# A third of one gate product computed in the last attention head instead of the gate stage

**Profiler page.** How to read it: one execution, slowest core, us unless ns; L and a number is a source line. 1 busy time by engine, 2 the same in 40 slices (tenths; PEclk the granted TensorE clock), 3 DMA queues, 4 the chain that set the end, 5 groups by cost and what they waited for, 6 DMA issues and landing times.

```text
span 1697.3 us, 26697 instructions
## 1 busy us (share of the span) xinstructions
PE 1661.5 (98%) x10629; PEld 1567.0 (92%) x10629; DVE 572.4 (34%) x906; ACT 505.6 (30%) x1209; POOL 360.6 (21%) x342
## 2 busy tenths in 40 slices
PE   8999999999999999999999999999999998699999
PEld 7999999999999999999998999898989897599977
DVE  5323233333200000023435353444344443555211
ACT  6111222111211111123434343534343443522200
POOL 3212211212121211233121211212121310422400
PEclk8999999999999999999999999999999999899999
DMA  5111111111121221343233333424242222543433
GB/s 166 38 38 49 37 49 37 37 37 49 43 88 66 80 77 65 90 132 86 66 105 89 98 97 86 109 70 114 73 118 61 77 68 74 160 148 121 152 100 99
DMA packets 208116, 142.16 MB, mean 84 GB/s; under 512 B 8342, under 2 KB 194278, under 8 KB 208028
## 3 DMA queue, kind: packets, MB, share of 16 engines
q1 hardware_dynamic: 208028, 140.94, 28.1%
HBM read 112.98 MB, written 27.93 MB: 83 GB/s over the span
## 4 chain that ended last, share of the span: by engine, by line
PE 94%; ACT 2%; DMA 1%; DVE 1%; issue 1%; POOL 0%; SPq 0%; ACTq 0%; DVEq 0%; POOLq 0%
PE bank_p L70 17%; PE bank_p L71 17%; PE bank_p L72 17%; PE bank_o L1117 5%; PE bank_z L1065 4%; PE bank_z L71 3%; PE bank_z L70 3%; PE bank_z L72 3%; PE bank_s L70 3%; PE bank_s L71 3%; PE bank_s L72 3%; PE bank_o L71 3%; PE bank_o L70 2%; PE bank_o L72 2%; PE bank_t L1106 2%; PE bank_t L1078 2%
## 5 line engine op out<-in xcount | busy, mean ns | idle before, releaser
L70 PE MATMUL bank_p<-x_hi,w_hi 128*128 128x384 f32 (+1 forms) x768 | 262.9, 342 | 0.7 <-ACT c_part L499 0.7
L72 PE MATMUL bank_p<-x_hi,w_lo 128*128 128x384 f32 (+1 forms) x768 | 261.1, 340 | 0.0
L71 PE MATMUL bank_p<-x_lo,w_hi 128*128 128x384 f32 (+1 forms) x768 | 260.8, 340 | 0.0
L153 POOL TENSOR_TENSOR w_lo<-w_raw,w_hi 128x1024 fp32r<-128x1024 f32 x56 | 139.6, 2492 | 550.6 <-ACT w_hi L148 550.6
L70 PE MATMUL bank_p<-wqkv_hi,x_hi 128*128 128x384 f32 (+1 forms) x640 | 218.1, 341 | 0.0
L72 PE MATMUL bank_p<-wqkv_hi,x_lo 128*128 128x384 f32 (+1 forms) x640 | 211.6, 331 | 0.0
L71 PE MATMUL bank_p<-wqkv_lo,x_hi 128*128 128x384 f32 (+1 forms) x640 | 211.4, 330 | 0.0
L70 PEld LDWEIGHTS bank_p<-x_hi,w_hi 128*128 128x128 f32 x768 | 144.8, 189 | 2.7 <-DVE conv_out L634 1.6
L72 PEld LDWEIGHTS bank_p<-x_hi,w_lo 128*128 128x128 f32 x768 | 144.6, 188 | 0.0
L71 PEld LDWEIGHTS bank_p<-x_lo,w_hi 128*128 128x128 f32 x768 | 144.6, 188 | 0.0
L1396 DVE TENSOR_TENSOR_SCAN one_minus_beta<-one_minus_beta 128x1040 f32<-128x1040 f32 (+8 forms) x72 | 118.0, 1639 | 46.0 <-ACT one_minus_beta L1234 46.0
(11 more groups left out here) (281 smaller groups left out, 3335.4 us busy)
## 6 DMA issues: line engine op xcount, KB each, us to landing
w_raw<-in_w_in SPq DMA_DIRECT2D x48, 512.0 KB, 3.8
cache_k_rows<-in_cache_k SPq DMA_DIRECT2D x64, 256.0 KB, 3.7
cache_v_rows<-in_cache_v SPq DMA_DIRECT2D x64, 256.0 KB, 4.6
wqkv_raw<-in_w_in SPq DMA_DIRECT2D x24, 512.0 KB, 5.3
m_part_scratch<-gates_out SPq DMA_DIRECT2D x8, 576.0 KB, 2.8
gate_scratch<-gates_out SPq DMA_DIRECT2D x8, 576.0 KB, 2.8
gate_s<-gate_scratch SPq DMA_DIRECT2D x8, 576.0 KB, 3.8
m_part<-m_part_scratch SPq DMA_DIRECT2D x8, 576.0 KB, 4.8
```

The source lines that it names most:

```text
L70: pe.matmul(out, lh(k), rh(k), start=k == 0, stop=False)
L71: pe.matmul(out, lh(k), rl(k), start=False, stop=False)
L72: mm = pe.matmul(out, ll(k), rh(k), start=False, stop=k == KC - 1)
L153: pool.tensor_tensor(self.lo[:, s, :, :], self.raw[:, s, :, :], self.hi[:, s, :, :].bitcast(F32), ALU.subtract).then_inc(self.lo_ok, 1)
```

**Timings so far.**

| what | value |
|---|---|
| time, median of three runs | 1700.82 us |
| the three runs | 1700.53 to 1701.08 us |
| span of the profiled execution | 1697.3 us |
| TensorE busy | 1661.5 us, 98% of the span |
| VectorE busy | 572.4 us, 34% |
| ScalarE busy | 505.6 us, 30% |
| GpSimd busy | 360.6 us, 21% |
| memory read and written | 112.98 MB and 27.93 MB |
| a 512 KB weight tile, from issue to landing (median) | 3.8 us |
| chain that ended last | TensorE 94%, ScalarE 2%, every other part 1% or less |

**Computes.**

```python
def merge_out(x, y_c, y_s, g_c, g_s, w_conv_o, w_sb_o, w_o):
    m = (jax.nn.sigmoid(g_c) * jnp.einsum('btc,cd->btd', y_c, w_conv_o)
         + jax.nn.sigmoid(g_s) * jnp.einsum('bte,ed->btd', y_s, w_sb_o))
    return x + jnp.einsum('btd,de->bte', m, w_o)

# y_c = silu(z_c) * (B * causal_depthwise_conv3(C * h))     short-conv branch, 1024 channels
# y_s = silu(z_s) * sum_s A[t,s] v_s                        stick-breaking attention, 8 heads
# A[t,s] = beta[t,s] * prod_{s<j<t} (1 - beta[t,j]),  beta = sigmoid(q.k/sqrt(d))
# g_c, g_s, z_c, z_s, q, k, v, B, C, h: column blocks of norm(x) @ w_in + b_in
```

**Modification.** For the first six of the eight channel blocks, the product of y_c's first chunk (384 tokens) with W_co leaves the gate stage. In its place VectorE copies sigmoid(g_c) of this chunk to the output tile, so m1 in memory holds the gate alone there. The hi and lo halves of y_c's first chunk are stored in a new scratch tensor of 2 x 128 x 8 x 384 numbers at the start of the gate stage. In the last head they are loaded into the tiles that held W_qkv's halves; the W_co tile of each block is loaded and split in the one-slot z weight buffer; slots 1 to 6 each compute one block's product, VectorE multiplies it by the gate loaded from m1, and the result is stored back. The third chunk of the last head's z gate moves from slot 3 to ahead of slot 1, and the loads and splits of the first W_so tiles move later.

```diff
 LIVE_CHUNKS = [(a - META, e - META) for a, e in CHL]
+LATE = 384
+LATE_BLOCKS = 6
+LATE_PAIRS = LATE_BLOCKS // 2
...
         return c.bias[:, bass.ds(i + OFF[name] // P, 1)]
+    def gates_before(i, b, late):
+        if late:
+            return i * 16 + 8 * b
+        return 8 * LATE_BLOCKS + 9 * (2 * i + b - LATE_BLOCKS)
...
         sp.dma_start(d["conv_sample"][0].rearrange("b j c -> (b j) c"), last_rows[2:18, :]).then_inc(stored, 16)
+        sp.wait_ge(yl_ok, 3 * KC)
+        sp.dma_start(d["yc"][0], yh[:, :, 0:LATE].bitcast(F32)).then_inc(yc_stored, 16)
+        sp.dma_start(d["yc"][1], yl[:, :, 0:LATE].bitcast(F32)).then_inc(yc_stored, 16)
         with sp.Fori(0, KC // 2 - 1) as i:
             two_blocks(i, True)
         two_blocks(KC // 2 - 1, False)
+        sp.wait_ge(yc_stored, 32)
         sp.wait_ge(stored, 32)
...
-        def two_blocks(i, first):
+        def two_blocks(i, first, late):
             for j in range(6):
                 b = 2 * i + j // 3
                 wg.ready(pe, i, j)
                 for n, (c0, c1) in enumerate(CHL):
+                    if late and j % 3 == 1 and n == 0:
+                        continue
                     if j % 3 == 0:
                         if first and j == 0 and n == 2:
                             pe.wait_ge(last_out, 1)
                         pe.wait_ge(s_ok, 3 * b + n + 1)
                     elif j % 3 == 1:
-                        if first and j == 1 and n == 0:
+                        if first and j == 1 and n == 1:
                             pe.wait_ge(yl_ok, 3 * KC)
...
-        two_blocks(0, True)
-        with pe.Fori(1, KC // 2) as i:
-            two_blocks(i, False)
+        two_blocks(0, True, True)
+        with pe.Fori(1, LATE_PAIRS) as i:
+            two_blocks(i, False, True)
+        for i in range(LATE_PAIRS, KC // 2):
+            two_blocks(i, False, False)
...
                 for n, (c0, c1) in enumerate(CHL):
-                    hold(act, g_full, 9 * m + n + 1)
+                    hold(act, g_full, g0 + n + 1)
                     act.activation(gate[:, c0 - META:c1 - META], g_banks[n][:, 0:c1 - c0], ACT.Sigmoid,
                                    bias=bias("g_c", m)).then_inc(g_ok, 1)
                 split(2)
-                act.wait_ge(g_full, 9 * m + 6)
+                act.wait_ge(g_full, g0 + 3 + n_co)
                 split(3)
                 if b and not more:
+                    act.wait_ge(yc_stored, 32)
                     first_splits(act)
                 act.wait_ge(s_stored, 16 * m + 16)
                 for n, (c0, c1) in enumerate(CHL):
-                    hold(act, g_full, 9 * m + 6 + n + 1)
+                    hold(act, g_full, g0 + 3 + n_co + n + 1)
                     act.activation(outs[:, 1, c0 - META:c1 - META], g_banks[n][:, 0:c1 - c0], ACT.Sigmoid,
                                    bias=bias("g_s", m)).then_inc(s_ok, 1)
                 split(4)
         act.wait_ge(yl_ok, 3 * KC)
-        with act.Fori(0, KC // 2 - 1) as i:
-            two_blocks(i, True)
-        two_blocks(KC // 2 - 1, False)
+        with act.Fori(0, LATE_PAIRS) as i:
+            two_blocks(i, True, True)
+        for i in range(LATE_PAIRS, KC // 2):
+            two_blocks(i, i + 1 < KC // 2, False)
...
-        with dve.Fori(0, KC) as i:
+        def gated(i, late):
+            g0 = 8 * i if late else 8 * LATE_BLOCKS + 9 * (i - LATE_BLOCKS)
             dve.wait_ge(m_stored, 16 * i + 16)
             for n, (c0, c1) in enumerate(CHL):
-                dve.wait_ge(g_full, 9 * i + 3 + n + 1)
                 dve.wait_ge(g_ok, 3 * i + n + 1)
+                if late and n == 0:
+                    dve.tensor_copy(outs[:, 0, 0:LATE], gate[:, 0:LATE]).then_inc(m_ok, 1)
+                    continue
+                dve.wait_ge(g_full, g0 + (2 if late else 3) + n + 1)
                 dve.tensor_tensor(outs[:, 0, c0 - META:c1 - META], g_banks[n][:, 0:c1 - c0],
                                   gate[:, c0 - META:c1 - META], ALU.mult).then_inc(m_ok, 1)
+        with dve.Fori(0, LATE_BLOCKS) as i:
+            gated(i, True)
+        for i in range(LATE_BLOCKS, KC):
+            gated(i, False)
     def y_c_used(eng):
-        eng.wait_ge(g_full, 9 * (KC - 1) + 6)
+        eng.wait_ge(g_full, gates_before(KC // 2 - 1, 1, False) + 6)
+        eng.wait_ge(yc_stored, 32)
...
     qbd, ot, zs, os = buf.qbd, buf.ot, buf.zs, buf.os
-    y_again = w3[:, :, :].rearrange("p k e -> p (k e)")
+    w3_flat = w3[:, :, :].rearrange("p k e -> p (k e)")
+    y_again = w3_flat[:, 0:2 * LIVE]
+    co_gate = [w3_flat[:, 2 * LIVE + s * LATE:2 * LIVE + (s + 1) * LATE] for s in range(2)]
+    co_cols = d["w_conv_o"][0].rearrange("(k p) (n e) -> p k n e", p=P, e=P)
...
         return FIRST_P + NPROJ * h - 1, c.bank_p[(FIRST_P + par - 1) % 2]
+    def co_bank(b):
+        return proj_bank(HEADS - 1, (HEADS - 1) % 2, 2 + b)
...
+        def load_co(b):
+            wz.load(sp, HEADS + b, 0, co_cols[:, :, bass.ds(b, 1), :])
+            if b >= 2:
+                sp.wait_ge(co_stored[b % 2], 16 * (b // 2))
+            sp.dma_start(co_gate[b % 2], d["m1"][b][:, 0:LATE]).then_inc(co_gate_in[b % 2], 16)
+        def store_co(b):
+            sp.wait_ge(proj_out, co_bank(b)[0] + 1 + 2)
+            sp.dma_start(d["m1"][b][:, 0:LATE], co_gate[b % 2]).then_inc(co_stored[b % 2], 16)
         def head(h, par, pairs, nxt, nxt2):
...
                 load_bias(sp, h + 1)
+            else:
+                sp.wait_ge(proj_ok, FIRST_P + NPROJ * (HEADS - 1) - 1)
+                sp.dma_start(w3h[:, :, :].bitcast(F32), d["yc"][0]).then_inc(yc_in, 16)
+                sp.dma_start(w3l[:, :, :].bitcast(F32), d["yc"][1]).then_inc(yc_in, 16)
+                sp.wait_ge(w3_lo, 4 * HEADS)
             for slot in range(UNITS):
+                if not nxt:
+                    if 2 <= slot < LATE_BLOCKS + 2:
+                        store_co(slot - 2)
+                    if slot < LATE_BLOCKS:
+                        load_co(slot)
                 if slot <= 3:
...
                     if k == 0:
-                        sp.wait_ge(w3_lo, 4 * HEADS)
                         sp.wait_ge(y_stored, 16 * HEADS)
                     if k >= 2:
                         sp.wait_ge(yl_ok, k - 1)
                     sp.dma_start(y_again[:, (k % 2) * LIVE:(k % 2 + 1) * LIVE], d["ys"][k]).then_inc(y_in[k % 2], 16)
-                if slot == UNITS - 4 and not nxt:
-                    sp.wait_ge(proj_ok, FIRST_P + NPROJ * (HEADS - 1))
+                if slot == LATE_BLOCKS + 1 and not nxt:
+                    sp.wait_ge(proj_ok, co_bank(LATE_BLOCKS - 1)[0] + 1)
                     following.first_loads(sp)
...
                 following.weights.start_pool(pool)
-                for k in range(HEADS - 1):
-                    pool.wait_ge(yh_ok, k + 1)
-                    pool.tensor_tensor(c.xl[:, k, 0:LIVE], y_again[:, (k % 2) * LIVE:(k % 2 + 1) * LIVE],
-                                       c.xh[:, k, 0:LIVE].bitcast(F32), ALU.subtract).then_inc(yl_ok, 1)
-                    if k == HEADS - 4:
-                        following.weights.split_lo(pool, 0, 0)
-                        following.weights.split_lo(pool, 0, 1)
+                for slot in range(UNITS):
+                    for k in Y_AGAIN.get(slot, []):
+                        pool.wait_ge(yh_ok, k + 1)
+                        pool.tensor_tensor(c.xl[:, k, 0:LIVE], y_again[:, (k % 2) * LIVE:(k % 2 + 1) * LIVE],
+                                           c.xh[:, k, 0:LIVE].bitcast(F32), ALU.subtract).then_inc(yl_ok, 1)
+                    if slot < LATE_BLOCKS:
+                        wz.split_lo(pool, HEADS + slot, 0)
+                following.weights.split_lo(pool, 0, 0)
+                following.weights.split_lo(pool, 0, 1)
...
             wz.product(pe, 0, bank[:, 0:c1 - c0], x_moving(c, c0, c1), range(KC - 2, KC)).then_inc(proj_ok, 1)
+        def late_product(b):
+            num, bank = co_bank(b)
+            if b == 0:
+                pe.wait_ge(yc_in, 32)
+            wz.ready(pe, HEADS + b, 0)
+            pe.wait_ge(proj_out, num + 1)
+            wz.product(pe, 0, bank[:, 0:LATE], (lambda k: w3h[:, k, :], lambda k: w3l[:, k, :])).then_inc(proj_ok, 1)
...
             cache_scores(h, plan, 1)
-            if nxt:
-                silu_gate(h, 2, z_bank(h, par, 2))
+            silu_gate(h, 2, z_bank(h, par, 2))
             for slot in range(1, UNITS + 1):
...
                     project(h + 1, u, proj_bank(h, par, 2 + u))
-                elif slot == LATE_Z:
-                    silu_gate(h, 2, z_bank(h, par, 2))
+                elif slot <= LATE_BLOCKS:
+                    late_product(slot - 1)
                 weighed = 0
...
             betas(h, par, 0, plan)
-            if nxt:
-                z_sigmoid(h, 2, z_bank(h, par, 2))
+            z_sigmoid(h, 2, z_bank(h, par, 2))
+            if not nxt:
+                wz.split_hi(act, HEADS, 0)
```

(30 more changed lines are left out.)

**Effect.** Run time went up by 0.9%.

The changed kernel takes 1715.39 us, the median of four runs (1714.60 to 1717.17); beside it the kernel before took 1700.67 us. The ratio is 1.009 with a 95% interval of [1.0078, 1.0102]: slower by 0.9%, some 15 us. The span of the profiled execution is 1713.3 us; memory read and written rose to 120.45 MB and 32.25 MB.

What follows compares the result with a forecast made beforehand. TensorE was taken to bound both stages, never resting in the gate stage but waiting in the last head. 1700.8 - 24.9 (gate stage) + 14 (last head) = about 1690 us, range 1678 to 1704.

Steps and rivals of the forecast that it cites:

- The gate stage: Gate stage, where TensorE never rests: taking six products of 4.15 us out shortens it by all of 24.9 us.
- the size of the last head's growth: Last head: grows by 14 us, as about 11 of the 24.9 us of products are hidden and the rest paid.
- TensorE's waits: Last head: the two largest, on VectorE's beta product and ScalarE's copy of turned weights, make 8.0 + 7.2 = 15.2 us.
- 11.6 us a block: Last head, each moved block: load 3.8, splits 1.05 and 2.58, product 4.15 us, if nothing overlaps.
- The other side: Last head: blocks and y_s chunks alternate in one in-order queue, growth 28 us, time 1704; chance of slower 0.21.
- every product at 4.15 us: Time between the ends of two successive 384-column products in the gate stage, also used for products moved to the last head.
- traffic: Last head: added traffic, about 3 MB of y_c first, delays GpSimd's y_s subtractions and ScalarE's y_s wait; no separate size.

**Why the prediction was wrong.**

The prediction gave 1690 us, with 0.69 for faster; the change made the kernel slower, 1715.4 us.

**Main cause.** In the last head the W_co tiles of the moved products and the chunks of y_s that are loaded again for the merge are chained to each other by the fixed order of three engines. SyncE issues a slot's y_s chunk behind the load of its W_co tile, which waits until GpSimd has made the lo half of the tile before; ScalarE and GpSimd take the y_s chunk before the W_co tile. So the fourth block's product waits for the splits of a y_s chunk, those of the fifth and sixth for a y_s transfer of 5.9 and 5.4 us and its splits, and the next transfer starts only after that. Three steps of the head (from one slot's VectorE scan to the next) grew from 7.4, 4.1 and 7.4 us to 16.0, 14.6 and 15.0. Splitting the weight tile ahead of y_s on ScalarE and GpSimd, with nothing else changed, took the kernel from 1715.4 to 1698.1 us, a ratio to the kernel before of 0.9991 [0.9982, 1.0001]. The run swapped both engines at once, so their shares are not known.

**What was right.** The gate stage, with six products taken out, was to give 6 x 4.15 = 24.9 us; the changed kernel is 24.3 us ahead when the last head begins.

**The step that failed: the size of the last head's growth.** The prediction said that this head would grow by 14 us, because about 11 of the 24.9 us of products would fall into TensorE's waits, of which it counted 15.2. It grew by 40.1, which is 26.1 more. Of these the order of the splits is 18.0 (the head takes 107.2 us, and 89.2 with the weight tile split first); the other 8.1 stay with the better order, and are for the most part products that found no wait to hide in. The sum had no term for the new loads and splits: the prediction worked out 11.6 us a block for load, two splits and product, and of this only the product entered the sum. Two readings went wrong.

First, the waits were added up over the whole head, and it was not read where in the head they lie. TensorE's waits in the kernel before, from the scan of slot 0 to that of slot 4, where the first three products went:

```profile
PE bank_t L1078 <- ACT a_turned L1272: 1.9, 2, 1.4
PE bank_z L1065 <- ACT beta L1234: 1.7, 1, 1.7
PE bank_t L1106 <- DVE beta L1400: 0.9, 1, 0.9
```

And from there to the merge:

```profile
PE bank_o L1117 <- ACT a_turned L1272: 7.2, 4, 4.5
PE bank_t L1106 <- DVE beta L1400: 7.2, 3, 3.1
```

Of the 15.2 us counted, 14.4 lie in the second part. In the first there were 4.5 us in all, and blocks 0 to 2 were hidden hardly at all: they cost 4.4, 3.4 and 4.2 us where a product takes 4.15 (the third is the difference of one step, 10.0 us with six blocks moved and 5.7 with two).

Second, half of the late waits exist only because y_s is reloaded there: with the reload left out of the kernel before, they fall from 15.5 to 7.5 us. Products that themselves need ScalarE, GpSimd and SyncE for their weights did not fill these waits in the order chosen; they lengthened them. Blocks 3 to 5 cost 8.6 + 10.4 + 7.7 = 26.7 us for 12.45 us of products. With the weight tile split first they cost 3.0 + 2.8 + 3.2 = 9.0, so some 3.5 us were hidden after all. That head grows by 22.1 us, against 24.2 gained ahead of it, which is about the 2.2 us between 1700.29 and 1698.12, a difference that the interval does not tell from none.

**The other side was named, and priced too low.** As the strongest way to a slower kernel the prediction gave that blocks and y_s chunks alternate in one in-order queue, and put it at 28 us of growth and 1704 us. That queue is one half of the mechanism that came; the opposite order of the splits on ScalarE and GpSimd is the other, and was not named. The 28 us have no terms, so which of them was too small cannot be said. The prediction counted every product at 4.15 us, the length in the gate stage; one product behind such a wait took 7.0 us, because TensorE's clock was low. In the three long steps the granted clock was 0.79, 0.65 and 0.77. The change did not bring the low clock there: in the same steps of the kernel before it was 0.98, 0.50 and 0.60. With the weight tile split first it was 1.00, 1.00 and 0.84.

**Not the cause: traffic, or the blocks as such.** The last head moves 20.91 MB instead of 12.13, yet a y_s chunk lands 5.9 us after its issue (median), before 6.5. With two blocks moved instead of six the kernel took 1701.2 us, not a third of the loss more than before; the steps from its slot 4 to slot 7 are those of the kernel before.

**What stays open.** With the y_s reload left out of both kernels the change still costs 5.2 us (1691.0 against 1685.8). There TensorE waits 5.0 us for lo halves of W_co, which points at the single weight buffer, and 5.0 us for the sample tokens' output, where it waited 0.8 without the change: ScalarE stands 5.37 us at a W_so tile, whose load the change issues later. No run took either away. With y_s in place the wait for the sample tokens' output is 0.8 us in both kernels, and the longest wait is that for the last y_s chunks ahead of the last slot: 9.7 us, 4.5 before and 9.3 with the weight tile split first. It goes when the reload is left out; nothing else was tried against it.

**What to carry to other kernels.**

Waits are room for other work only where they lie: split the list of waits by slot, and ask of each whether the work to be moved needs the engine or the queue that causes it. When a second stream of loads and splits is put into a stretch that already has one, write down each in-order engine's list side by side and look for a pair that stands in one order on the queue that loads and in the other on the engine that splits; swapping two blocks of code was worth 17 us here. Put the tile that the busiest engine waits for ahead of what is only needed at the stage's end.

**What the runs showed of the hardware.**

VectorE and GpSimd slow each other down. In the kernel before, the scan of slot 3 had GpSimd idle and that of slot 4, a little shorter, ran beside a GpSimd subtraction (timeline of VectorE, then of GpSimd, then the scan of slot 4 with the y_s reload left out):

```profile
1447.35 1.52 DVE L1396 TENSOR_TENSOR_SCAN one_minus_beta<-one_minus_beta 128x656 f32<-128x656 f32 x1 [2.39 <-ACT one_minus_beta L1234]
...
1455.84 3.18 DVE L1396 TENSOR_TENSOR_SCAN one_minus_beta<-one_minus_beta 128x640 f32<-128x640 f32 x1 [1.55 <-ACT one_minus_beta L1234]
```

```profile
1455.05 2.62 POOL L992 TENSOR_TENSOR x_lo<-wqkv_raw,x_hi 128x1152 fp32r<-128x1152 f32 x1 [36.36 <-ACT x_hi L1297]
1458.34 3.09 POOL L992 TENSOR_TENSOR x_lo<-wqkv_raw,x_hi 128x1152 fp32r<-128x1152 f32 x1 [0.67 <-ACT x_hi L1297]
```

```profile
1454.34 1.49 DVE L1383 TENSOR_TENSOR_SCAN one_minus_beta<-one_minus_beta 128x640 f32<-128x640 f32 x1 [1.55 <-ACT one_minus_beta L1222]
```

3.18 us for 640 elements against 1.52 for 656, and 1.49 for the same scan without the subtraction. The subtraction ends at 1457.67 and the scan 1.35 us later, little less than a whole scan takes: by these spans, which are rough for GpSimd, it made hardly any headway while the subtraction ran. The second subtraction, begun before the scan had ended, takes 3.09 us instead of 2.62. So a GpSimd split can cost the chain of the head twice, by its own time and by VectorE's delay. The Trainium skill, "GPSIMD Engine Reference", section "Specifications", says that GpSimd shares its SBUF interfaces with VectorE and contends with VectorE instructions that read two inputs there; the trace agrees, with 3.18 against 1.52 us.

A moved product that came behind a long wait began at TensorE's lower clock: after the wait of 5.38 us ahead of block 4 its matmuls came 0.32 us apart at first, the lower level (1.2 GHz), and 0.17 at the end (2.4 GHz). The Trainium skill, "TensorE: Matmul & The Clock Gate", section "HAM oscillation — how this bites in real kernels", describes the same, that products which wait for data anew each round start at the lower clock each time; the trace agrees: the products of blocks 3, 4 and 5 waited 5.55, 5.38 and 5.12 us, and each began with matmuls 0.32 us apart.
